# The sample's value projection from one stationary tile of rounded rows and remainders: 16 products per head in place of 24

**Profile.** How to read it: one execution, slowest core, us unless ns; L and a number is a source line. 1 busy time by engine, 2 the same in 40 slices (tenths; PEclk the granted TensorE clock), 3 DMA queues, 4 the chain that set the end, 5 groups by cost and what they waited for, 6 DMA issues and landing times.

```text
span 1010.4 us, 16760 instructions
## 1 busy us (share of the span) xinstructions
PE 964.9 (95%) x5977; PEld 849.7 (84%) x5977; DVE 671.7 (66%) x865; ACT 550.9 (55%) x616; POOL 268.2 (27%) x184
## 2 busy tenths in 40 slices
PE   5999899999999999899999999999899999999986
PEld 3999789889978987899999987777788888888874
DVE  5496669759867965711111115389999899898976
ACT  5645534826453482343333224366777787877753
POOL 1014214323422332243443344014201101010162
PEclk9999999999999999899999999999999999999998
DMA  8552131314223222232233268469999999999977
GB/s 285 199 176 64 48 116 53 102 28 143 64 55 116 55 69 71 63 88 83 83 85 97 88 196 302 179 232 342 381 413 414 412 415 413 414 414 414 412 200 194
DMA packets 148840, 201.56 MB, mean 199 GB/s; under 512 B 14664, under 2 KB 91870, under 8 KB 148676
## 3 DMA queue, kind: packets, MB, share of 16 engines
q1 hardware_dynamic: 140586, 173.66, 49.4%
q0 software_dynamic: 4656, 16.21, 5.3%
q10 hardware_dynamic: 3562, 11.23, 2.9%
HBM read 177.11 MB, written 23.97 MB: 199 GB/s over the span
## 4 chain that ended last, share of the span: by engine, by line
PE 73%; DVE 13%; issue 5%; ACT 3%; DMA 2%; POOL 2%; DVEq 1%; POOLq 0%; ACTq 0%; SPq 0%
PE PJ L490 61%; DVE MEM L1864 2%; PE NM L1420 2%; DVE MEM_R L2134 2%; POOL MEM L869 2%; PE PJ L1356 2%; PE MS L1389 1%; DVE MEM L1964 1%; PE MS L1627 1%; DMA MEM<-expert_rows,MEM 1%; PE NM L1562 1%; PE MS L1412 1%; DMA MEM<-in_x_prompt_dram 1%; DVE MEM_R L2050 1%; DVE M_Y L1971 1%
## 5 line engine op out<-in xcount | busy, mean ns | idle before, releaser
L490 PE MATMUL PJ<-MEM_R 128*128 128x272 f32 (+2 forms) x5016 | 802.0, 320 | 11.4 <-DVE MEM_R L2260 2.7
L490 PEld LDWEIGHTS PJ<-MEM_R 128*128 128x128 f32 x5016 | 720.8, 190 | 74.3 <-issue 9.0
L745 POOL TENSOR_TENSOR MEM_R<-RAW,MEM_R 128x1024 fp32r<-128x1024 f32 x72 | 178.5, 2487 | 343.0 <-ACT MEM_R L893 343.0
L2134 DVE TENSOR_TENSOR MEM_R<-CHUNK,MEM_R 128x2048 fp32r<-128x2048 f32 x100 | 225.0, 2289 | 15.8 <-ACT MEM_R L1161 14.5
L1161 ACT CAST MEM_R<-CHUNK 128x2048 fp32r<-128x2048 f32 x100 | 189.4, 1913 | 18.6 <-PE PJ L490 7.1
L893 ACT CAST MEM_R<-RAW 128x1024 fp32r<-128x1024 f32 x81 | 84.2, 1048 | 123.2 <-DMA RAW<-in_w_pb_dram 42.3
L2034 DVE TENSOR_TENSOR MERGED<-PJ,MEM 128x544 f32<-128x544 f32 x14 | 10.1, 725 | 132.4 <-PE PJ L490 132.4
L825 POOL COPY MEM<-MEM 128x1 uint32 (+1 forms) x16 | 20.3, 1270 | 226.6 <-PE MS L1627 226.6
L1864 DVE SCALAR_TENSOR_TENSOR MEM<-MEM 128x548 f32<-128x548 f32 x72 | 58.9, 818 | 8.5 <-DVE MEM L1864 0.9
L955 ACT COPY MEM<-PJ 128x272 f32<-128x272 f32 x24 | 9.1, 377 | 41.3 <-PE PJ L490 41.3
L1179 ACT CAST MEM_R<-MS 128x1024 fp32r<-128x1024 f32 x17 | 17.3, 1016 | 24.4 <-PE MS L1627 24.4
(11 more groups left out here) (341 smaller groups left out, 937.4 us busy)
## 6 DMA issues: line engine op xcount, KB each, us to landing
CHUNK<-in_w_gate_dram SPq DMA_DIRECT2D x34, 1024.0 KB, 8.5
CHUNK<-in_w_up_dram SPq DMA_DIRECT2D x34, 1024.0 KB, 10.0
CHUNK<-in_w_down_dram SPq DMA_DIRECT2D x34, 1024.0 KB, 9.1
RAW<-in_w_in_dram SPq DMA_DIRECT2D x56, 512.0 KB, 3.7
expert_rows<-MEM ACTq DMA_DIRECT2D x15, 512.0 KB, 6.0
expert_rows<-MEM SPq DMA_DIRECT2D x10, 512.0 KB
kept_rows<-MEM SPq DMA_DIRECT2D x4, 1024.0 KB
RAW<-in_w_pa_dram SPq DMA_DIRECT2D x8, 512.0 KB, 3.6
```

What stands on the lines that cost most here:

```text
L490: ins = pe.matmul(out, w(a), x(b), start=first and n == 0, stop=last and n == 2)
L745: tt(lo, raw[slot], hi.bitcast(F32), ALU.subtract).then_inc(lo_done, 1)
L2134: tt(moe_hl[c][1], moe_raw[c], moe_hl[c][0].bitcast(F32), ALU.subtract).then_inc(chunk_lo[c], 1)
```

**Timings so far.**

| | us |
|---|---|
| time, median of 3 runs (lowest to highest) | 1011.85 (1010.19 to 1013.21) |
| span of the profiled execution | 1010.4 |
| PE busy | 964.9 (95%) |
| DVE busy | 671.7 (66%) |
| ACT busy | 550.9 (55%) |
| POOL busy | 268.2 (27%) |
| share of PE in the chain that ended last | 73% |
| share of DVE in it | 13% |

**Reference program.**

```python
def _layer(x, conv_prev, h0, C0, n0, m0, p):
    ...
    xn = _rmsnorm(x, g_mix)
    z = xn @ w_in                       # float32, D_MODEL = 1024
    c0 = CONV_CH                        # 3072
    v = z[..., c0:c0 + D_M]             # 4 heads x 256
    o = z[..., c0 + D_M:c0 + 2 * D_M]
    ...
    conv_out, conv_state = _causal_conv(z[..., :c0], conv_prev, conv_w, conv_b)
    lru_y, h_last = _rg_lru(conv_out[..., :D_LRU], h0, lru_wr, lru_br, lru_wi, lru_bi, lru_lambda)
    qk = jax.nn.silu(conv_out[..., D_LRU:])
    ...
    hm, C, n, m = _mlstm(q, k, v.reshape(Bn, L, M_HEADS, M_HD), i_pre, f_pre, C0, n0, m0)
```

**Change tried.**

`xs` holds for each of the 8 row tiles the sample's 32 rounded columns and its 32 remainders side by side, 64 stationary columns; GpSimd copies them there once, when the input has been split. For the sample one product `xs` by hi gives hi by hi in rows 0 to 31 and lo by hi in rows 32 to 63, and a second, `xs[0:32]` by lo, adds to rows 0 to 31. ScalarE then copies the two row blocks out one after the other, and VectorE adds the second to the first, once per head, behind the two convolutions. Before, the sample's stationary tile was 128 columns wide, its 32 columns and 96 more. The padding and an unused constant go, with their steps on GpSimd.

```diff
@@ gpsimd
-            const(pool.memset(at("xpad", P - LS, mem=rounded).bitcast(F32), 0.0))
...
-            then(pool.memset(sel, 1.0))
...
-            const(pool.affine_select(out=sel, in_=sel, compare_op=ALU.is_equal, fill=0.0, base=0,
-                                     pattern=[[1, H], [0, P]], channel_multiplier=-1))
...
+            pool.wait_ge(x_split, 2 * J)
+            for m, x in enumerate((xh, xl)):
+                const(pool.tensor_copy(xs[:, :, m * LS:(m + 1) * LS], x[:, :, LP:N].bitcast(F32)))
@@ scalar, second_part
-                emptied(act.copy(v[0:LS, JP, :], pj(1)[0:LS, 0, 0:HD]))
+                act.copy(v[0:LS, JP, :], pj(1)[0:LS, 0, 0:HD])
+                emptied(act.copy(v_low, pj(1)[LS:2 * LS, 0, 0:HD]))
@@ tensor, values
-                for j in range(J):
-                    if j == JP:
-                        pe.wait_ge(pj_free, use_of(hd, 7) + 1)
-                    out = pj(j // JP)[:, (j % JP) // 2, (j % 2) * HD:(j % 2 + 1) * HD]
+                for j in range(JP):
+                    out = pj(0)[:, j // 2, (j % 2) * HD:(j % 2 + 1) * HD]
                     for kt in range(KT):
-                        last = three_passes(pe, out, lambda a: xflat[a][:, kt * N + P * j:kt * N + P * (j + 1)],
+                        last = three_passes(pe, out, lambda a: (xh, xl)[a][:, kt, tok(j)],
                                             lambda a: hl_values[a][:, :, kt, :], kt == 0, kt == KT - 1)
-                    if j >= JP - 1:
-                        last.then_inc(pj_full, 1)
+                last.then_inc(pj_full, 1)
+                pe.wait_ge(pj_free, use_of(hd, 7) + 1)
+                if isinstance(hd, int) and hd == 0:
+                    pe.wait_ge(consts, NCONST + 2)
+                out = pj(1)[:, 0, 0:HD]
+                for kt in range(KT):
+                    if kt == 0:
+                        pe.matmul(out[0:2 * LS], xs[:, kt, :], hl_values[0][:, :, kt, :], start=True, stop=False)
+                    last = pe.matmul(out[0:LS], xs[:, kt, 0:LS], hl_values[1][:, :, kt, :], start=False, stop=False)
+                    if kt:
+                        last = pe.matmul(out[0:2 * LS], xs[:, kt, :], hl_values[0][:, :, kt, :], start=False, stop=kt == KT - 1)
+                last.then_inc(pj_full, 1)
@@ vector, second_part
                 conv(hd, 4)
                 conv(hd, 5)
+                dve.wait_ge(pj_free, use_of(hd, 7) + 3)
+                st.do(tt(v[0:LS, JP, :], v[0:LS, JP, :], v_low, ALU.add))
                 lru(hd, 0)
                 lru(hd, 1)
```

More of the change, by code:

```diff
@@ L133, in hawk_mlstm_hmoe_kernel @@
         for name, n in (
-            ("xh", KT * N), ("xl", KT * N), ("xpad", P - LS), ("w", RS * 2 * KT * P),
+            ("xh", KT * N), ("xl", KT * N), ("xs", KT * 2 * LS), ("w", RS * 2 * KT * P),
             ("lru", KT * N), ("my", KT * N), ("mb", H * N), ("en", H * N),
@@ L139, in hawk_mlstm_hmoe_kernel @@
             ("in", H * LS), ("n0rep", CT * P), ("n0row", HD),
-            ("ident", P), ("ones", P), ("tri", P), ("sel", H * P), ("v1", P), ("v2", P), ("v1t", P), ("v2t", P),
+            ("ident", P), ("ones", P), ("tri", P), ("sel", 3 * P), ("v1", P), ("v2", P), ("v1t", P), ("v2t", P),
             ("bd", CT * 2 * P), ("cols", J * 2 * H), ("cstate", 2 * PAD * NCT), ("lst", 2 * KT),
-            ("small", 96), ("sig", 2 * N), ("counts", NE + EXTRA + 2 + P),
+            ("small", 72), ("sig", 2 * N), ("counts", NE + EXTRA + 2 + P),
         ):
@@ L185, in hawk_mlstm_hmoe_kernel @@
         xh, xl = parts("xh", KT, N)
-        xflat = [at("xh", KT * N + P - LS, plus=m * KT * N, mem=rounded) for m in range(2)]
+        xs = at("xs", KT, 2 * LS, mem=rounded)
+        v_low = at("sel", HD)[0:LS]
         lru_y, m_y = source("LRU_Y", "lru", KT, N), source("M_Y", "my", KT, N)
@@ L213, in hawk_mlstm_hmoe_kernel @@
         ident, ones, tri = at("ident", P), at("ones", P), at("tri", P)
-        sel = at("sel", H, P)
         v1, v2, v1t, v2t = at("v1", P), at("v2", P), at("v1t", P), at("v2t", P)
@@ L430, in hawk_mlstm_hmoe_kernel @@
         CONSTS, LATE_CONSTS = [0], [0]
-        NCONST, NLATE = 12, 13
+        NCONST, NLATE = 9, 13
         ORDER = [JP] + list(range(JP))
         HALF = D // 2
-        V_HEAD = 62
+        V_HEAD = 63
         FIN_SETS = (range(0, 3), range(3, J))
```

**Estimate beforehand.** At the end of the value projections, TensorE was taken to bound head 0 and VectorE heads 1 to 3. Head 0's -0.94 us plus 0.1 us gave about -0.9 us, so 1011.0 us, range 1009.2 to 1012.5.

**Outcome.** New time over old: 1.0077, so slower.

| | before | after |
|---|---|---|
| time, median (4 runs each) | 1012.09 us | 1019.86 us (1018.06 to 1020.28) |
| ratio, with its 95% interval | | 1.0077 [1.0058, 1.0096] |
| span of the profiled execution | 1010.4 us | 1018.2 us |

A forecast was written before the change was run, and what follows sets the result against it.

The forecast's parts named there:

- The eight products fewer save about 1 us per head: End of each head's value projection: eight fewer products at about 0.117 us each give back 0.94 us, 3.7 over four heads.
- In heads 1 to 3 that is off the path: Gates after the values in heads 1 to 3: TensorE waits 1.2 us for VectorE in place of 0.26, gaining nothing.
- Head 0 moves all behind it forward by 0.94 us: Head 0 has no wait for VectorE, so its gates, projections 8 and 9 and all behind them come 0.94 us earlier.
- The added work finds room: ScalarE's 0.36 us copy and VectorE's 0.3 to 0.4 us addition fit; GpSimd's copies could cost 0.1 to 0.2 us.
- The sum, -0.9 us: Whole kernel: -0.94 us from head 0 plus 0.1 us of cost, about -0.9 us.
- The other side: Rival: TensorE feeds the wait for VectorE, so all four heads' savings arrive, 3.7 us, 1008.1 us; faster by over 0.3%, chance 0.08.

**Why the prediction was wrong.**

The measured outcome, +7.8 us (ratio 1.0077), has one main cause, and the prediction had no term for it. The new tile `xs` takes 512 words of SBUF ahead of the weight buffers where the padding took 96, so those buffers start 1664 bytes further on, which is 128 bytes more than a multiple of 256. With that the packets of the expert weights, most of them 2048 bytes, take 87.6 ns on average and not 84.0. The expert stage moves 399 GB/s and not 413, and an expert takes 18.40 us, bound by the loop of transfer, rounding and remainder, where TensorE had bound it at 17.81. The kernel before with this layout and nothing else of the change had the same ratio, 1.0078. The change with the weight buffers on their old addresses was left with 1.0016. And the kernel before, with nothing but unused bytes put ahead of these buffers, took 1.0062 with 128 bytes, 1.0064 with 64 and 0.9995 with 256.

**The eight products fewer save about 1 us per head.** Right, and a little more than the 0.94 us forecast: from the copy of the prompt's values to that of the sample's 1.83 us in place of 2.85 in head 0, and 1.74 in place of 2.77 in head 1. Tiles of 64 and 32 columns go at 0.109 to 0.114 us a product, those of 128 at 0.115 to 0.119.

**In heads 1 to 3 that is off the path.** Right. The claim was that the gates behind the values wait for VectorE anyway. They wait for its convolution 4.4 us in three times, where they had waited 0.8 us. What TensorE saves, it waits. The chain of waits shows it too. The first of the gates' products of heads 1, 2 and 3 start here before:

```profile
176.62 2.11 PE PJ L1356 x8
...
263.88 2.11 PE PJ L1356 x8
...
351.22 2.11 PE PJ L1356 x8
```

And here after:

```profile
175.02 2.11 PE PJ L1364 x8
...
262.45 2.11 PE PJ L1364 x8
...
349.91 2.11 PE PJ L1364 x8
```

A head takes 87.26 and 87.34 us before, 87.43 and 87.46 after.

**Head 0 moves all behind it forward by 0.94 us.** Right in kind, and about half of it arrives. The copy of the prompt's values and the first product of the gates in head 0, before:

```profile
82.67 1.02 ACT L991 COPY MEM<-PJ 128x1024 f32<-128x1024 f32 x1 [8.79 <-PE PJ L490]
...
86.05 2.12 PE L1356 MATMUL PJ<-MEM 128*128 128x274 f32 x8
```

And after:

```profile
83.26 1.01 ACT L990 COPY MEM<-PJ 128x1024 f32<-128x1024 f32 x1 [8.79 <-PE PJ L490]
...
85.63 2.12 PE L1364 MATMUL PJ<-MEM 128*128 128x274 f32 x8
```

The gates follow the copy by 2.37 us in place of 3.38. How much of this 1.0 us reaches head 3 can't be read from these two traces alone, because the profiled execution of before has a stretch of lower clock between heads 0 and 1. From 110 to 125 us it reads, before and then after:

```profile
110.00:125.00 15.00, 11.92 (x68) 9.24 (x67) 10.67 (x32) 5.57 (x11) 5.99 (x7) 0.89 0.13 36
```

```profile
110.00:125.00 15.00, 11.89 (x79) 9.68 (x78) 11.91 (x31) 6.18 (x14) 6.03 (x7) 1.00 0.11 32
```

The scores' products there take 4.57 us in the chain, and 3.02 after: 1.55 us that aren't the change's. The traces of the other kernels allow a comparison of like with like. From that copy in head 0 to the first of the gates' products of head 3, after took 266.64 us, the change with the weight buffers at their old places 266.64, and the kernel before in the layout of after 267.14, all three without such a stretch. With it, the change with all buffers 2048 bytes further on took 268.13 us, and the kernel before 268.55, and 268.59 with 128 or 256 unused bytes; with 64 bytes it took 268.18. So 0.4 to 0.5 us arrive, by one trace less.

**The added work finds room.** Not quite. ScalarE's second copy (0.36 us) ends before the gates' products, and VectorE's idle time behind the convolutions is still 1.76 us with the addition (0.41 us) in front of it. But in all three kernels with the change a head takes 87.37 to 87.46 us from gates to gates, and in the five without it 87.26 to 87.34. Which of the added steps costs this 0.1 us per head was not tried, nor what GpSimd's copies cost at the start.

**The sum, -0.9 us.** With the weight buffers at their old places, and 2048 bytes further on, the change took 1.0016 [1.0003, 1.0029] and 1.0016 [1.0007, 1.0026] of the time of the kernel before: slightly slower, not slightly faster. In those runs the mean granted clock over the span was 0.989 and 0.987, and 0.991 in the runs of the kernel before beside them. For each 0.01 of clock the time falls by 5.8 us among the 19 runs of the kernel before, and by 4.2 and 2.8 us among the 10 of each changed kernel, so by an estimate from them 1 to 2 us go with the clock, which is the size of the difference. The profiled executions of both changed kernels have a granted clock of 0.83 from 965 to 975 us, where that of the kernel before has 1.00. Whether the change lowers the clock or the runs fell so was not tried, so the small loss stays open.

**The other side.** The prediction's only rival was faster by 3.7 us; slower by over 0.3% got a chance of 0.04. The step that failed is the one that priced the change as a list of instructions: the sum had terms for head 0 and the start, and none for the expert stage, where 7.0 of the 7.8 us arose. The diff also had lines that issue nothing, the sizes in the table of tensors, and they move the SBUF side of nearly every transfer. The page of before showed how little was spare: in the expert stage the DMA engines were busy all the time at 413 GB/s while TensorE, without a pause, set the pace. A stage so balanced has little to spare for a loss of rate: 3.4% less rate became 3.3% more time per expert.

The Trainium skill, page "DMA: Bandwidth & Descriptors", section "How a descriptor splits into AXI transactions", says that a descriptor that doesn't start at a multiple of 256 bytes has its first transaction begin at the boundary below it, and that the bytes fetched ahead of its start still cost beats of 32 bytes. By an estimate from that page, if the old place was a multiple of 256, a packet of 2048 bytes would have 68 beats in place of 64 when it starts 128 bytes further on, 89.2 ns from the measured 84.0, and 66 beats with 64 bytes, 86.6 ns; measured were 87.6 and 87.3 ns on average. The trace agrees with the period of 256 bytes and with the size of the loss, but not with its growth by the distance.

It does not agree with a rule on each packet's own start either. In the expert stage GpSimd also gathers rows of 4096 bytes into a buffer that lies 32 bytes short of a multiple of 256 from the weight buffers in every one of these kernels, so the two can't both start at a multiple of 256. Before, and with the 256 unused bytes, these packets took 159.0 ns each, as fast as the weights' own of 4096 bytes; in the kernels with the slow layouts they took 166.7 to 167.1 ns on average, and even the stores of the experts' rows 160.6 to 160.8 in place of 159.0. Here the measurement decides: a shift of these buffers by 64 or 128 bytes slows all the traffic of the stage, and by what mechanism stays open.

**What to carry to other kernels.**

A line in a table of buffers is a change to every buffer behind it: before a tensor is added or resized, work out how far the buffers move that the large transfers write, and keep the shift a multiple of 256 bytes, here worth 0.6 to 0.8% of the kernel. Where a stage has both the DMA engines and TensorE at 100%, look at the duration of single packets: here 84 ns for every one was the fast layout, and a spread up to 96 ns and beyond the slow one. And an edit that carries its own layout is tested with the layout alone, which costs one line.

**What the runs showed of the hardware.**

- With the buffers of the expert weights moved by 64, 128 or 1664 bytes, packets of 2048 bytes took 87.3 to 87.6 ns and not 84.0, and the weights' packets of 4096 bytes 164.0 to 164.2 ns and not 159.0; moved by 256 or 2048 bytes, they took 84.0 to 84.2 and 159.0 to 159.1 ns.
- At the start of the kernel the picture is mixed. The wait for the first tile of the input, from its issue, was 6.28 us before, 6.21 and 6.40 us in the kernels with the change and shifts of 0 and 2048 bytes, and 6.71 to 6.75 us with shifts of 128 and 1664; but on another chip it was 5.40 us with a shift of 64 bytes and 5.35 us with 256.
- GpSimd's indirect gathers (128 rows of 4096 bytes) take longer in the same kernels. Their line before, with min, median and max in ns:

```profile
L820 POOL DMA_INDIRECT MEM<-t_rows,MEM x18: 965/970/2837, 667.4 to 961.5; - x18
```

And after:

```profile
L819 POOL DMA_INDIRECT MEM<-t_rows,MEM x18: 970/2728/2814, 667.6 to 965.3; - x18
```

With 256 bytes of shift the median was 970 ns, with 64 bytes 2696 ns. That the instruction waits for room behind the slower transfers would fit, but was not tried.
